# A hybrid decoder layer: the subtraction that splits the down weights goes from DVE to Pool

## The diff under test

Pool does the 22 subtractions for `wd_lo`, one behind the other, each as soon as `wd_hi` of its step is there. DVE does them no longer; the rest of its order stays. No buffer and no wait of another engine changes.

```diff
         @block.gpsimd
         def _(pool):
...
+            for f in range(NF):
+                src, _, _ = loaded(("down", f - f % 2))
+                pool.wait_ge(wd_hi_out, f + 1)
+                pool.tensor_tensor(wd_lo[:, f % RING, :], src[:, (f % 2) * D:(f % 2 + 1) * D],
+                                  wd_hi[:, f % RING, :].bitcast(F32), ALU.subtract).then_inc(wd_lo_out, 1)
...
         @block.vector
         def _(dve):
...
             dve.wait_ge(x1_rms, 1)
-            def down_rest(f):
-
-                src, _, _ = loaded(("down", f - f % 2))
-                dve.wait_ge(wd_hi_out, f + 1)
-                dve.tensor_tensor(wd_lo[:, f % RING, :], src[:, (f % 2) * D:(f % 2 + 1) * D],
-                                  wd_hi[:, f % RING, :].bitcast(F32), ALU.subtract).then_inc(wd_lo_out, 1)
-
-            down_rest(0)
             for f in range(NF):
                 ff_convolve(2 * f)
                 ff_convolve(2 * f + 1)
                 dve.wait_ge(silu_out, f + 1)
                 dve.wait_ge(ff_chain, 6 * f + 6)
                 dve.tensor_tensor(gated[:, f % 2, :], silu_g[:, f % 2, :], acc_u[:, f % 2, :], ALU.mult).then_inc(gated_out, 1)
-                if f < NF - 1:
-                    down_rest(f + 1)
                 dve.wait_ge(act_hi_out, f + 1)
                 dve.tensor_tensor(act_lo[:, f % RING, :], gated[:, f % 2, :], act_hi[:, f % RING, :].bitcast(F32),
                                   ALU.subtract).then_inc(act_lo_out, 1)
```

## What the kernel has to compute

```python
D_MODEL, SEQ, D_FF, CONV_TAPS = 1024, 1024, 2816, 3

h = rms_norm(x, attn_norm_w)
q, k, v, bg, cg, u = split(h @ w_in)
attn = sliding_window_attention(rms_norm(q), rms_norm(k), v, sinks)   # window 128
conv = bg * causal_dwconv3(cg * u, conv_mix_w)
mix = concat(rms_norm(attn), rms_norm(conv))
x = x + mix @ w_out

h = rms_norm(x, ffn_norm_w)
up = causal_dwconv3(h @ w_up, ffn_conv_w)      # 1024 -> 2 * 2816
g, uu = split(up)
x = x + (silu(g) * uu) @ w_down                # 2816 -> 1024
```

## The kernel as it stood

| | before |
|---|---|
| time, median of 3 runs | 189.9 us (188.97 to 190.08) |
| profiled execution: span of its slowest core | 186.9 us |
| TensorE matmul busy | 179.4 us (96%) |
| TensorE weight load busy | 167.7 us (90%) |
| DVE busy | 121.8 us (65%) |
| ScalarE busy | 61.2 us (33%) |
| Pool busy | 9.0 us (5%) |
| chain that ended last: TensorE, DMA | 92%, 5% |
| granted TensorE clock, mean of the slowest core | 1.000 |

### One profiled run, no edit

The page is one execution under the profiler, slowest core; times in us unless marked ns, Lnnn a source line. Parts: engine busy times, 40 slices in busy tenths (PEclk is TensorE's granted clock), DMA queues, the critical chain, the costliest instruction groups (busy, mean ns, idle before and its releaser), DMA issues.

```text
span 186.9 us, 3521 instructions; the slowest of 8 cores (185.1 to 186.9 us)
## 1 busy us (share of the span) xinstructions
PE 179.4 (96%) x1363; PEld 167.7 (90%) x1363; DVE 121.8 (65%) x358; ACT 61.2 (33%) x140; POOL 9.0 (5%) x28
## 2 busy tenths in 40 slices
PE   7489999999999999999999999999999999999993
PEld 7268999799889999999999999999999999999981
DVE  0262210899416231499999999888888888888853
ACT  2221215086340142833333344222333333233130
POOL 1000000000020075000000000000000000000000
PEclk9999999999999999999999999999999999999999
DMA  5999999999977729999999999999999999500003
GB/s 100 180 407 347 331 337 349 344 344 331 351 252 231 226 77 330 294 335 331 342 340 342 347 324 356 338 344 337 309 321 333 289 326 300 221 0 0 4 0 112
DMA packets 8223, 50.38 MB, mean 270 GB/s; under 512 B 912, under 2 KB 1296, under 8 KB 2448
## 3 DMA queue, kind: packets, MB, share of 16 engines
q1 hardware_dynamic: 7632, 49.29, 79.0%
q10 hardware_dynamic: 576, 0.88, 1.9%
HBM read 49.64 MB, written 0.52 MB: 268 GB/s over the span
## 4 chain that ended last, share of the span: by engine, by line
PE 92%; DMA 5%; SPq 1%; DVE 0%; DVEq 0%; issue 0%
PE bank L499 70%; PE bank L677 16%; DMA ring<-weights 5%; PE bank L535 1%; PE bank L581 1%; PE bank L524 1%; PE bank L570 0%; PE bank L690 0%; SPq L296 0%; PE bank L548 0%; PE bank L588 0%; PE bank L626 0%; PE bank L565 0%; SPq L298 0%; DVE prob L901 0%; PE bank L610 0%
## 5 line engine op out<-in xcount | busy, mean ns | idle before, releaser
L499 PEld LDWEIGHTS bank<-x1g,ring 128*128 128x128 f32 x704 | 81.9, 190 | 1.6
L499 PE MATMUL bank<-x1g,ring 128*128 128x130 f32 x704 | 82.2, 275 | 0.0
L499 PE MATMUL bank<-xg,ring 128*128 128x132 f32 (+2 forms) x288 | 42.1, 305 | 3.2 <-DMA ring<-weights 3.2
L499 PEld LDWEIGHTS bank<-xg,ring 128*128 128x128 f32 x288 | 37.8, 199 | 7.1 <-DMA ring<-weights 4.3
L882 DVE TENSOR_TENSOR wd_lo<-ring,wd_hi 128x1024 fp32r<-128x1024 f32 x22 | 26.8, 1220 | 3.5 <-ACT wd_hi L465 3.5
L465 ACT ACTIVATE wd_hi<-ring 128x1024 fp32r<-128x1024 f32 x22 | 22.8, 1041 | 0.0
L677 PE MATMUL bank<-wd_hi,act_hi 128*128 128x512 f32 x44 | 19.1, 434 | 0.0
L478 ACT ACTIVATE act_hi<-gated 128x128 fp32r<-128x128 f32 x22 | 6.8, 311 | 36.9 <-DVE gated L891 36.9
L677 PE MATMUL bank<-wd_hi,act_lo 128*128 128x512 f32 x44 | 17.4, 395 | 0.0
L476 ACT ACTIVATE silu_g<-acc_g 128x128 f32<-128x128 f32 x22 | 6.8, 310 | 32.1 <-DVE acc_g L875 32.1
L677 PE MATMUL bank<-wd_lo,act_hi 128*128 128x512 f32 x44 | 17.2, 390 | 0.0
(11 more groups left out here) (116 smaller groups left out, 116.6 us busy)
## 6 DMA issues: line engine op xcount, KB each, us to landing
ring<-weights SPq DMA_DIRECT2D x45, 1024.0 KB, 10.7
xT<-x_cols SPq DMA_DIRECT2D x2, 257.0 KB, 7.1
xT<-x_cols ACTq DMA_DIRECT2D x2, 257.0 KB, 8.8
ring<-weights SPq DMA_DIRECT2D x2, 256.0 KB, 8.0
ring<-weights SPq DMA_DIRECT2D x1, 512.0 KB, 10.5
const_sb<-const SPq DMA_DIRECT2D x1, 256.5 KB, 10.0
out_rows<-prob ACTq DMA_DIRECT2D x1, 256.0 KB, 2.6
out_rows<-prob SPq DMA_DIRECT2D x2, 128.0 KB, 1.9
```

The costliest lines, as they stand in the source:

```text
L499: mm = pe.matmul(out, w[:, (t * KT + k) * P:(t * KT + k + 1) * P], rhs(k), start=k == 0, stop=k == KT - 1)
```

## A guess before measuring

TensorE was taken to bound the stage at 4.96 us a step until a DVE-Pool loop of 1.59, 2.4 and 2.23 us takes 6.2 (or 5.5). Over 21 steps that adds 11 to 26 us: likeliest 207 us, range 189 to 217.

## Measured

The edit cost 11.2% of the run time.

The kernel after takes 210.25 us (median; 210.07 to 211.27), before 189.56 us in the same comparison: it is slower by 20.7 us. Over fast runs alone (some executions of a kernel on 8 cores run a little longer at a lower granted clock and are left out there) the ratio is 1.1117, 95% interval 1.1077 to 1.1156; the two medians divide to 1.109. The profiled execution has a span of 208.5 us, 21.6 us more than before.

The account below looks back on a forecast made before the run.

Parts of the forecast that it names:

- Nothing to win on DVE: DVE's step: taking the 1.22 us subtraction off DVE is by itself worth nothing, as TensorE is busy throughout.
- Pool's price: Pool's own subtraction of 1024 columns: estimated at 2.4 us, which alone fits into TensorE's step of 4.96 us.
- two scalings: Pool's 403 ns for 130 columns, scaled to 1024: by columns 3.2 us, as DVE's subtraction went 1.7 us.
- The hold: DVE's operations with two SBUF operands (taps, gating, low part) stand still while Pool reads its two.
- its absence: Rival: Pool and DVE do not hold each other up; time stays at 189.9 us; chance of within 1%: 0.23.
- The loop: Gated product to rounded weights 1.59 us, Pool 2.4, taps to next gated product 2.23: 6.2 us, or 5.5.
- The sum: Whole kernel: 0.5 to 1.25 us over TensorE's step, 21 steps add 11 to 26 us: 201 to 216, likeliest 207.

## Review

### Why the prediction was right

The main cause: while Pool reads the raw and the rounded weights (2.44 us), DVE's taps (multiply-adds that read two operands from SBUF) stand still. DVE's step without Pool beside it is 3.66 us, with it 5.66, and TensorE's is 4.96; so DVE sets the pace of the channel mixer, and 189.6 us became 210.25. It is shown from three sides. With the accumulators of the taps in PSUM, and Pool subtracting as in the change, the kernel took 189.74 us; with Pool writing zeros for as long at the same place, and reading nothing, 189.49 us; with a subtraction of the same size on Pool added to the kernel before, on dead buffers and for nobody, 225.75 us (there the operation that stood still was the multiply in front of the taps).

- **Nothing to win on DVE.** The forecast held that 1.22 us off DVE is worth nothing, since TensorE was busy throughout. The run with the accumulators in PSUM shows it: the subtraction off DVE, no taps held, and a time within half a per cent of before (95% interval of the ratio 0.9981 to 1.0045). DVE also got less than 1.22 us back: its free step went from 4.33 us (gated products at 102.83 and 107.16 in the kernel before) to 3.66, mostly because the subtraction had covered a wait of 0.38 us for `act_hi`, which now stands open in every step.
- **Pool's price.** Estimated at 2.4 us, about midway between two scalings that gave 1.7 and 3.2; measured 2436 ns. Neither scaling came out, so that the middle fell so close is luck.
- **The hold.** That DVE's operations with two SBUF operands stand still while Pool reads was shown by no row of before; it was taken on trust, with about one chance in four left to its absence. The Trainium skill, "SBUF — State Buffer", section "Who interferes with whom", says that a DVE instruction with two SBUF inputs contends with a GpSimd instruction that reads SBUF and not with one that only writes it. The traces agree: 2.34 us for the second tap beside Pool's subtraction, 0.74 us for both taps beside Pool's fills or with the accumulators in PSUM.
- **The loop.** Each gated product lets ScalarE make the next rounded weights, which let Pool start just as DVE reaches the next taps. Forecast were 5.5 to 6.2 us a step, depending on whether the taps slip in ahead of Pool; measured 5.66, with the first of two ahead.
- **The sum** gave 207 us as likeliest, 3 us too low, and it was made of steps alone: 21 steps at about 0.8 us over TensorE's 4.96. The step came out 0.70 us over, which is 14.7 us in 21. In the two profiles the 21.6 us are 1.74 us up to the first gated product (81.15 to 82.89; the two profiled cores had both finished the scaling factors `r_f` at 76.18), 18.02 us from the first to the last (99.14 to 117.16 us; on all eight cores the same within 0.03), and 1.84 us from there to the end (6.61 to 8.45). What lies between 14.7 and 21.6 the forecast had left out. Before, DVE had been catching up: its early steps of 4.33 us took 5.0 us off 21 steps at 4.96 (104.2 against 99.1), and that lead is gone. The last step has no hold and gives 2.0 us back; one step lasts 6.02 us, 0.4 over the rest, and why is not shown. In the first step two of Pool's subtractions follow each other, and both halves are held. At the end TensorE had stood idle for 3.10 us waiting for `act_lo`, then the granted clock was 0.50, and its last matmuls took 0.63 us instead of 0.39. So the mechanism was right, and that the total came within 3 us is in part luck: a step taken too long made up for some of what was left out.

### What to carry to other kernels

Before an elementwise operation goes to Pool, ask what DVE reads while it runs. If those operations take two operands from SBUF, the move can cost DVE more than it saves: here a subtraction of 1.22 us went (0.67 us of DVE's step) and 2.00 us of standing still came. Such a hold shows in a profile as an operation that grew longer at the same shape, not as a wait with a releaser; putting one operand into PSUM (here the accumulators) let both engines run side by side.

### What the runs showed that was not expected

DVE's one-operand multiply from SBUF to SBUF (a tile of 128 columns times one factor per partition, 0.29 us) is held as well: it took 2.25 us beside Pool's reading where Pool subtracted for nobody, and 0.60 us beside Pool's fills, which let the two-operand taps pass. In the kernel after it meets Pool once, in the first step, and took 2.06 us (79.96 to 82.02). With its output in PSUM, where the accumulators lay there, it took 0.35 us and ran beside Pool's subtraction with no hold (123.06 to 123.41, Pool from 122.78 to 125.16). The Trainium skill, "SBUF — State Buffer", section "Who interferes with whom", says that `tensor_scalar` can enter a mode that takes both of DVE's ports and then contends with GpSimd. The durations from SBUF to SBUF, and the one with the output in PSUM, agree with that; that the multiply ran in that mode no run shows directly.
